# Expert rows scaled by their gate out of PSUM, scatter-added onto the residual in DRAM, and one DRAM copy as the program's end

## The chip, the cores and the metric

The program runs on one core of a Trainium2 chip. The metric is the device time of one launch in microseconds (us), as the median of the timed runs of the kernel. A profile comes from one profiled execution, whose span runs from its first to its last instruction.

## The reference, cut to what matters

One decoder layer over 512 tokens of width 1024 in float32. A token mixer gives the residual stream `x` (called x2 in the kernel), and a mixture of 32 experts, four for each token, is added to it:

```python
x = x + merged @ w_o[l]
hf = rms_norm(x, ffn_norm_g[l]).reshape(b * s, d)
logits = (h @ w_router + b_router).astype(jnp.float32)
top_val, top_idx = lax.top_k(logits, TOP_K)            # 4 of 32
gate = jax.nn.softmax(top_val, axis=-1)
# per expert, on blocks of 128 rows:
gu = xb @ w_gate_up[e] + b_gate_up[e]                   # 1024 -> 2048
act = g * jax.nn.sigmoid(SWIGLU_ALPHA * g) * (lin + 1.0)
y = act @ w_down[e] + b_down[e]                         # 1024 -> 1024
x = x + einsum('tk,tkd->td', gate, y_assign)            # sum of a token's four rows, each by its gate
```

## The kernel before

**Mixer.** The first third of the program (lines 958 to 1304) computes attention, convolution and memory branches for all 512 tokens, with weights in 1 MB tiles through a ring of SBUF slots. It ends with x2 (4 tiles of 128 tokens x 1024) in SBUF and its normed copy hf.

**Routing** (`routing_act`, `routing_pe`, `routing_dve`, the start of `routing_pool`). For each of the four token tiles t, ScalarE (ACT) stores hf to a DRAM scratch `hf_d` (line 514) and copies its transpose out of PSUM (line 517); TensorE (PE) makes logits, VectorE (DVE) takes the top four of each token and counts each choice's place within its expert. A pair of one-hot matrices per token tile and choice, `slot_is` (token to slot, line 771) and `row_at` (expert column times row number, line 772), multiplied on PE and summed over the 16 pairs (line 633), gives a table of 128 slots x 128 columns (a column is one block of 128 slots of one expert; columns 0 to 31 are the first blocks): which row stands in which slot. DVE turns it into `row` (token*4 + choice; 2^20 more where a slot is empty, line 776) and `tok` (row shifted right by 2, line 777). Then it scales the exponentials into the gates `gw` (line 784).

**Experts.** `iterations` runs a body for experts 0, 1, 2 by hand, 3 to 31 in a loop, and a last one. A 128-slot block is computed for each expert, though about 64 slots hold a token. In body(e):

- SP (the SyncE queue) loads eight 1 MB gate-up tiles of expert e and four down tiles of expert e-1 through the six slots of `ring` (lines 456, 458). It may load a tile when DVE has made the low part of the tile six before it.
- ACT rounds each tile to its high part `eh` (line 505, four buffers, each free when PE is done with the tile four before). DVE subtracts to the low part `el` (line 732). PE multiplies (xh,eh), (xh,el), (xl,eh): 96 matmuls for gate-up (line 661), 48 for down (line 677).
- POOL (GpSimd) gathers the tokens of expert e+1 from `hf_d` into `xg` with an indirect DMA (line 889). PE transposes them (line 641), ACT and DVE split them into `xh` (line 532) and `xl` (line 789). Empty slots are out of bounds and skipped.
- ACT copies the down result of expert e-2 out of PSUM into `yo` (line 550), and POOL scatters its 128 rows to `y_scratch`, a DRAM array of 2048 rows, at the numbers in `row` (line 894), empty slots skipped again. A scatter waits for the one before it to have landed.

**The end.** After the last scatter has landed SP loads `y_scratch` back as 16 tiles `yg` of 512 KB (line 486), DVE adds each, times its gate, onto x2 (line 855, four chained additions for each token tile), and SP stores each finished tile (line 490).

What sets the order is each engine's own instruction stream with waits on semaphores, as written. SP's queue, ACT's queue and POOL's software queue feed the same 16 DMA engines.

Of the kernel before, what the change touches and what calls it, by code (L numbers as in the profile page):

```python
# [16 lines left out]
F32 = mybir.dt.float32  # L17
# [146 lines left out]
def build(nc, a, out, stop_after_mixer=False):  # L164
    with ExitStack() as ctx:
# [6 lines left out]
        def sem(name):  # L172
            return ctx.enter_context(nc.semaphore(name))
# [81 lines left out]
        row = sb("row", [P, COLS], U32, 205)  # L255
        gw = sb("gw", [P, NT, TOPK], F32, 206.25)
# [5 lines left out]
        yg = sb("yg", [P, NT, TOPK, D], F32, 64)  # L262
# [27 lines left out]
        rowf = rcols(1152 + COLS, NT * TOPK)  # L290
        i8 = sb("i8", [P, NT, 8], U32, 193)
        rows = sb("rows", [P, NT * TOPK], U32, 193.375)
        lgT = sb("lgT", [E, SEQ], F32, 138)
        emptyf = oneh.rearrange("p x e -> p (x e)")[:, 0:COLS]
        slot_is = sb("slot_is", [P, NT * TOPK, P], F32, 154)
# [6 lines left out]
        y_d = nc.dram_tensor("y_scratch", (SEQ * TOPK, D), F32).ap()  # L302
# [95 lines left out]
        yg_in = [sem(f"yg_in{x_}") for x_ in range(NT * TOPK)]  # L398
        summed = sem("summed")
# [3 lines left out]
        SLOT = SIDE + 1  # L403
        ROUTE = SIDE
# [33 lines left out]
        def experts_sync(sp_):  # L438
# [45 lines left out]
            for t in range(NT):  # L484
                for k in range(TOPK):
                    sp_.dma_start(yg[:, t, k, :], y_d.rearrange("(t p k) d -> t k p d", p=P, k=TOPK)[t, k]).then_inc(yg_in[t * TOPK + k], 16)

            for t in range(NT):
                sp_.wait_ge(summed, 1 + t)
                sp_.dma_start(out[0][t * P:(t + 1) * P, :], x2[:, t, :]).then_inc(out_done, 16)  # L490
            sp_.wait_ge(out_done, 16 * NT)

        def routing_act(act):
# [18 lines left out]
            for t in range(NT):  # L512
                act.wait_ge(hf_done, t + 1)
                act.dma_start(hf_d[t * P:(t + 1) * P, :], hf[:, t, :]).then_inc(hf_out, 16)
                act.wait_ge(hf_turned, t + 1)
# [11 lines left out]
            i_.then_inc(gexp_done, 1)  # L527

# [16 lines left out]
            def save_y(e, used):  # L545
                act.wait_ge(e_used, used)
                if not (isinstance(e, int) and e == 0):
                    act.wait_ge(y_out, e * 16)
                for z_ in range(2):
                    i_ = act.activation(yo[:, 512 * z_:512 * z_ + 512], ps[:, 4 + z_, :], ACT.Copy)  # L550
                i_.then_inc(dn_free, 1)

# [24 lines left out]
            with act.If(many > BLK):  # L577
                with act.Fori(1, E * (NBLK - 1) + 1) as b:
# [11 lines left out]
                    for z_ in range(2):  # L590
                        i_ = act.activation(yo[:, 512 * z_:512 * z_ + 512], ps[:, 4 + z_, :], ACT.Copy)
                    i_.then_inc(more_y, 1)

        def routing_pe(pe):
# [39 lines left out]
            mm.then_inc(slots_done, 1)  # L634

# [57 lines left out]
            turn_x(0)  # L693
            pe.wait_ge(picks_ready, 1)
# [34 lines left out]
        def routing_dve(dve, link):  # L729
# [6 lines left out]
            link(dve.tensor_scalar(rowf, rows[:, :], 1.0, None, ALU.add))  # L736
# [37 lines left out]
            dve.wait_ge(slots_done, 1)  # L774
            link(dve.tensor_scalar(emptyf, ps[:, SLOT, 0:COLS], 0.5, float(NEVER), ALU.is_lt, ALU.mult))
            link(dve.scalar_tensor_tensor(row[:, :], ps[:, SLOT, 0:COLS], -1.0, emptyf, ALU.add, ALU.add))
            dve.tensor_scalar(tok[:, :], row[:, :], TOPK.bit_length() - 1, None, ALU.logical_shift_right).then_inc(tok_ready, 1)
# [7 lines left out]
            link(i_)  # L785
            def x_lo(e):
# [65 lines left out]
            for t in range(NT):  # L852
                for k in range(TOPK):
                    dve.wait_ge(yg_in[t * TOPK + k], 16)
                    i_ = dve.scalar_tensor_tensor(x2[:, t, :], yg[:, t, k, :], gw[:, t, k:k + 1], x2[:, t, :], ALU.mult, ALU.add)  # L855
                    if k < TOPK - 1:
                        link(i_)
                i_.then_inc(summed, 1)

# [616 lines left out]
```

## Time and profile before

| what | value |
|---|---|
| median of three timed runs | 1835.73 us (1834.42 to 1838.1) |
| span of the profiled execution | 1831.0 us |
| median less span | 4.7 us |
| mixer and routing, start to the first expert matmul | 0 to 636.6 us |
| experts | 636.6 to 1798.6 us |
| from the last scatter's landing to the end | 1798.6 to 1831.0 us |
| PE, DVE, ACT busy | 94%, 78%, 59% of the span |
| DMA moved | 481.64 MB |

The device time of the profiled execution is not listed apart from its span; the timed runs are other executions, so the difference of 4.7 us stands for what lies around the span. In what follows "share" of the DMA is the mean busy share of the core's 16 DMA engines, PEclk the granted clock of TensorE (1.0 is 2.4 GHz), and an arrow names what ended an idle time.

### The profile page before, as it was taken

The numbers are of one execution on the slowest core, as the hardware profiler recorded it, in microseconds if no ns is written. First come the engines' busy times: TensorE is split into PE (matmuls) and PEld (weight loads), VectorE is DVE, ScalarE is ACT, GpSimd is POOL, SyncE is SP. The second block draws the span as 40 slices with busy tenths as digits, with TensorE's granted clock in tenths as the row PEclk, the third lists the DMA queues.
The fourth block names the chain that finished last, engine by engine and source line by source line (L and its number), as shares of the span: only waits on it lengthen the run. The fifth ranks groups of instructions, "written<-read, shape, count | busy, mean of one in ns | idle before, by whom it ended". The sixth has DMA issues, their size and how long they took to land.

```text
span 1831.0 us, 22041 instructions
## 1 busy us (share of the span) xinstructions
PE 1715.4 (94%) x7826; PEld 1386.0 (76%) x7826; DVE 1425.6 (78%) x1124; ACT 1084.4 (59%) x965; POOL 224.5 (12%) x186
## 2 busy tenths in 40 slices
PE   6999999989997589999999999999999999999991
PEld 5777766668885478888888888888888888888871
DVE  5672543344449679999999999999999999999994
ACT  6443243461232267777777767777777777777770
POOL 2000000000017101121111112111111211121110
PEclk9999999899998799999999999999999999999996
DMA  7222211103252279999999989998999999899966
GB/s 241 93 92 92 69 47 46 46 24 115 92 168 113 82 269 374 354 371 371 378 350 365 380 358 359 370 381 350 361 384 372 355 370 384 348 366 377 375 243 235
DMA packets 107913, 481.64 MB, mean 263 GB/s; under 512 B 13057, under 2 KB 13057, under 8 KB 75009
## 3 DMA queue, kind: packets, MB, share of 16 engines
q1 hardware_dynamic: 96544, 458.26, 65.2%
q0 software_dynamic: 10752, 20.75, 3.2%
q10 hardware_dynamic: 576, 2.10, 0.3%
q8 instruction: 26, 0.43, 0.1%
q14 instruction: 15, 0.11, 0.0%
HBM read 477.38 MB, written 20.97 MB: 272 GB/s over the span
## 4 chain that ended last, share of the span: by engine, by line
PE 87%; DVE 7%; ACT 3%; issue 1%; DMA 1%; POOL 0%; SPq 0%; DVEq 0%; POOLq 0%; ACTq 0%
PE ps L661 38%; PE ps L677 19%; PE ps L1138 18%; PE ps L648 2%; PE ps L641 2%; PE ps L655 2%; PE ps L1187 1%; PE ps L1199 1%; PE ps L1210 1%; PE ps L670 1%; DVE braw L1372 1%; DMA yg<-y_scratch 1%; DVE wl L1265 1%; DVE x L855 1%; PE ps L1149 1%
## 5 line engine op out<-in xcount | busy, mean ns | idle before, releaser
L732 DVE TENSOR_TENSOR el<-ring,eh 128x2048 fp32r<-128x2048 f32 x384 | 862.3, 2285 | 74.4 <-ACT eh L505 74.4
L505 ACT ACTIVATE eh<-ring 128x2048 fp32r<-128x2048 f32 x384 | 730.1, 1921 | 183.9 <-PE ps L661 152.3
L661 PE MATMUL ps<-eh,xh 128*128 128x512 f32 x1024 | 282.0, 397 | 0.8 <-DVE xl L789 0.8
L661 PE MATMUL ps<-el,xh 128*128 128x512 f32 x1024 | 274.5, 390 | 0.0
L661 PE MATMUL ps<-eh,xl 128*128 128x512 f32 x1024 | 274.1, 389 | 0.0
L661 PEld LDWEIGHTS ps<-eh,xh 128*128 128x128 f32 x1024 | 193.4, 189 | 44.5 <-DVE xl L789 1.7
L661 PEld LDWEIGHTS ps<-el,xh 128*128 128x128 f32 x1024 | 192.8, 188 | 40.3
L661 PEld LDWEIGHTS ps<-eh,xl 128*128 128x128 f32 x1024 | 192.5, 188 | 40.0
L677 PE MATMUL ps<-eh,ah 128*128 128x512 f32 x512 | 165.0, 404 | 0.0
L1265 DVE TENSOR_TENSOR wl<-ring,wh 128x2048 fp32r<-128x2048 f32 x40 | 91.6, 2290 | 91.2 <-ACT wh L995 91.2
L1138 PE MATMUL ps<-hh,wh 128*128 128x512 f32 x384 | 159.4, 415 | 0.0
L677 PE MATMUL ps<-el,ah 128*128 128x512 f32 x512 | 158.2, 390 | 0.0
L677 PE MATMUL ps<-eh,al 128*128 128x512 f32 x512 | 158.2, 390 | 0.0
L1138 PE MATMUL ps<-hh,wl 128*128 128x512 f32 x384 | 152.5, 397 | 0.0
L1138 PE MATMUL ps<-hl,wh 128*128 128x512 f32 x384 | 152.3, 397 | 0.0
L893 POOL COPY now<-row 128x1 uint32 (+1 forms) x32 | 12.5, 390 | 918.9 <-ACT yo L550 918.9
L995 ACT ACTIVATE wh<-ring 128x2048 fp32r<-128x2048 f32 x40 | 76.3, 1909 | 77.8 <-PE ps L1138 77.7
L677 PEld LDWEIGHTS ps<-eh,ah 128*128 128x128 f32 x512 | 96.6, 189 | 22.4 <-DVE al L796 0.2
L677 PEld LDWEIGHTS ps<-el,ah 128*128 128x128 f32 x512 | 96.5, 189 | 20.7
L677 PEld LDWEIGHTS ps<-eh,al 128*128 128x128 f32 x512 | 96.4, 188 | 20.2
L550 ACT ACTIVATE yo<-ps 128x512 f32<-128x512 f32 x64 | 34.7, 594 | 117.6 <-PE ps L677 117.6
L1138 PEld LDWEIGHTS ps<-hh,wl 128*128 128x128 f32 x384 | 74.0, 193 | 17.3 <-issue 2.4
(264 smaller groups left out, 2006.3 us busy)
## 6 DMA issues: line engine op xcount, KB each, us to landing
ring<-in_w_gate_up_dram SPq DMA_DIRECT2D x256, 1024.0 KB, 7.9
ring<-in_w_down_dram SPq DMA_DIRECT2D x128, 1024.0 KB, 7.6
ring<-in_w_in_dram SPq DMA_DIRECT2D x26, 1024.0 KB, 5.1
yg<-y_scratch SPq DMA_DIRECT2D x16, 512.0 KB, 11.2
ring<-in_w_mem_kv_dram SPq DMA_DIRECT2D x4, 1024.0 KB, 6.6
ring<-in_w_o_dram SPq DMA_DIRECT2D x4, 1024.0 KB, 5.0
xm<-in_x_dram SPq DMA_DIRECT2D x4, 512.0 KB, 10.5
ring<-in_w_br_sb_dram SPq DMA_DIRECT2D x2, 1024.0 KB, 4.9
```

The costliest lines, as they stand in the source:

```text
L505: act.activation(eh[:, n % BUFS, :], ring[:, n % SLOTS, :], ACT.Copy).then_inc(w_hi, 1)
L550: i_ = act.activation(yo[:, 512 * z_:512 * z_ + 512], ps[:, 4 + z_, :], ACT.Copy)
L641: mm = pe.transpose(ps[:, 6 + k // 4, (k % 4) * P:(k % 4 + 1) * P], xg[:, k * P:(k + 1) * P], ident[:, :])
L648: mm = pe.transpose(ps[:, 6 + k // 4, (k % 4) * P:(k % 4 + 1) * P], ac[:, k * P:(k + 1) * P], ident[:, :])
L655: pe.matmul(ps[:, n, :], pick[:, bass.ds(e * P, P)], ebias[:, 512 * n:512 * n + 512], start=True, stop=False)
L661: mm = pe.matmul(ps[:, n, :], x_[:, k, :], w_[:, k % BUFS, 512 * n:512 * n + 512], start=False, stop=(k == GU - 1 and z_ == 2))
L670: pe.matmul(ps[:, 4 + n, :], pick[:, bass.ds(e * P, P)], ebias[:, 2 * FF + 512 * n:2 * FF + 512 * n + 512], start=True, stop=False)
L677: mm = pe.matmul(ps[:, 4 + n, :], x_[:, 2 * m + kk, :], w_[:, m % BUFS, FF * kk + 512 * n:FF * kk + 512 * n + 512], start=False, stop=(m = ...
L732: dve.tensor_tensor(el[:, n % BUFS, :], ring[:, n % SLOTS, :], eh[:, n % BUFS, :].bitcast(F32), ALU.subtract).then_inc(w_lo, 1)
L995: act.activation(split(n)[0], ring[:, s, :], ACT.Copy).then_inc(w_hi, 1)
L1138: mm = pe.matmul(chunk(g, c), lhs, rhs, start=(t == 0 and k == 0 and z_ == 0), stop=(t == last and k == 3 and z_ == 2))
L1265: dve.tensor_tensor(lo, ring[:, n % SLOTS_MIX, :], hi.bitcast(F32), ALU.subtract).then_inc(w_lo, 1)
```

## The change

The gate is applied before the scatter and not after it, so the four rows of a token can be added in DRAM:

- A second table, `gslot`, says which gate belongs to each slot. It is made as the first: 16 one-hot matrices on DVE (`row_at` is written again, now with the gate), 16 matmuls on PE into a free PSUM bank, one copy. ACT waits for it before its first expert body, PE before the first expert's matmuls.
- ACT's copy of a down result takes `gslot`'s column of that expert as its scale.
- ACT stores x2 to a DRAM array `acc_d` of 512 + 128 rows during routing: four stores, and a fifth that fills the 128 extra rows.
- `row` now holds the token number. An empty slot p gets row 512 + p, and is written there instead of being skipped. `tok` is computed straight from the table.
- The scatter adds in DRAM (`compute_op=ALU.add`) onto `acc_d`.
- `yg`, its 16 loads, the 16 DVE additions and the four stores are gone. SP copies `acc_d`'s first 512 rows to the output in one DMA.

```diff
@@ experts_sync
-            for t in range(NT):
-                for k in range(TOPK):
-                    sp_.dma_start(yg[:, t, k, :], y_d.rearrange("(t p k) d -> t k p d", p=P, k=TOPK)[t, k]).then_inc(yg_in[t * TOPK + k], 16)
-
-            for t in range(NT):
-                sp_.wait_ge(summed, 1 + t)
-                sp_.dma_start(out[0][t * P:(t + 1) * P, :], x2[:, t, :]).then_inc(out_done, 16)
-            sp_.wait_ge(out_done, 16 * NT)
+            sp_.dma_start(out[0], acc_d[0:SEQ, :]).then_inc(out_done, 16)
+            sp_.wait_ge(out_done, 16)
@@ routing_act
                 act.dma_start(hf_d[t * P:(t + 1) * P, :], hf[:, t, :]).then_inc(hf_out, 16)
+                act.dma_start(acc_d[t * P:(t + 1) * P, :], x2[:, t, :]).then_inc(acc_in, 16)
                 act.wait_ge(hf_turned, t + 1)
...
             i_.then_inc(gexp_done, 1)
+            act.dma_start(acc_d[SEQ:SEQ + P, :], x2[:, 0, :]).then_inc(acc_in, 16)
...
-                    i_ = act.activation(yo[:, 512 * z_:512 * z_ + 512], ps[:, 4 + z_, :], ACT.Copy)
+                    i_ = act.activation(yo[:, 512 * z_:512 * z_ + 512], ps[:, 4 + z_, :], ACT.Copy, scale=gslot[:, bass.ds(e, 1)])
                 i_.then_inc(dn_free, 1)
+
+            act.wait_ge(gslot_ready, 1)
@@ routing_pe
             mm.then_inc(slots_done, 1)
+            for x_ in range(NT * TOPK):
+                pe.wait_ge(gate_at_ready, x_ + 1)
+                mm = pe.matmul(ps[:, GSLOT, 0:COLS], slot_is[:, x_, :], row_at[:, x_, :], start=(x_ == 0), stop=(x_ == NT * TOPK - 1))
+            mm.then_inc(gslot_summed, 1)
...
             turn_x(0)
+            pe.wait_ge(gslot_ready, 1)
@@ routing_dve
-            link(dve.tensor_scalar(rowf, rows[:, :], 1.0, None, ALU.add))
+            dve.tensor_scalar(rowf, rows[:, 0:NT * TOPK], 1.0, None, ALU.add)
+            link(dve.tensor_scalar(dumpf, rows[:, NT * TOPK:NT * TOPK + 1], 1.0, None, ALU.add))
...
             dve.wait_ge(slots_done, 1)
+            dve.tensor_scalar(dumpf_at, ps[:, SLOT, 0:COLS], 0.5, dumpf, ALU.is_lt, ALU.mult)
             link(dve.tensor_scalar(emptyf, ps[:, SLOT, 0:COLS], 0.5, float(NEVER), ALU.is_lt, ALU.mult))
-            link(dve.scalar_tensor_tensor(row[:, :], ps[:, SLOT, 0:COLS], -1.0, emptyf, ALU.add, ALU.add))
-            dve.tensor_scalar(tok[:, :], row[:, :], TOPK.bit_length() - 1, None, ALU.logical_shift_right).then_inc(tok_ready, 1)
+            dve.scalar_tensor_tensor(tok[:, :], ps[:, SLOT, 0:COLS], -1.0, emptyf, ALU.add, ALU.add).then_inc(tok_ready, 1)
+            dve.scalar_tensor_tensor(row[:, :], ps[:, SLOT, 0:COLS], -1.0, dumpf_at, ALU.add, ALU.add)
...
             link(i_)
+            for x_ in range(NT * TOPK):
+                dve.tensor_scalar(row_at[:, x_, :], iotaf, tif[:, x_:x_ + 1], gw[:, x_ // TOPK, x_ % TOPK:x_ % TOPK + 1],
+                                  ALU.is_equal, ALU.mult).then_inc(gate_at_ready, 1)
+            dve.wait_ge(gslot_summed, 1)
+            dve.tensor_copy(gslot[:, :], ps[:, GSLOT, 0:COLS]).then_inc(gslot_ready, 1)
...
-            for t in range(NT):
-                for k in range(TOPK):
-                    dve.wait_ge(yg_in[t * TOPK + k], 16)
-                    i_ = dve.scalar_tensor_tensor(x2[:, t, :], yg[:, t, k, :], gw[:, t, k:k + 1], x2[:, t, :], ALU.mult, ALU.add)
...
@@ routing_pool
-                pool.indirect_dma_start(y_d[:, :], bass.IndirectOffsetOnAxis(ap=now[:, 1:2], axis=0), yo[:, :], None,
-                                        bounds_check=column + (SEQ * TOPK - 1), oob_is_err=False).then_inc(into, 16)
+                pool.indirect_dma_start(acc_d[:, :], bass.IndirectOffsetOnAxis(ap=now[:, 1:2], axis=0), yo[:, :], None,
+                                        bounds_check=column + (SEQ + P - 1), oob_is_err=True, compute_op=ALU.add).then_inc(into, 16)
...
             gather(0, xg_in)
+            pool.wait_ge(acc_in, 16 * (NT + 1))
...
-            pool.iota(rows[:, :], pattern=[[TOPK * P, NT], [1, TOPK]], base=0, channel_multiplier=TOPK).then_inc(rmade, 1)
+            after(pool.iota(rows[:, 0:NT * TOPK], pattern=[[P, NT], [0, TOPK]], base=0, channel_multiplier=1))
+            pool.iota(rows[:, NT * TOPK:NT * TOPK + 1], pattern=[[1, 1]], base=SEQ, channel_multiplier=1).then_inc(rmade, 1)
```

Where it moves instructions. On ACT, at the end of routing, before the change (eh is the high part of a weight tile, gw the exponentials, xh the high part of the gathered tokens; x_66 is x2; the semaphores that a row waits for stand in brackets):

```order
L509 ACTIVATE lgT<-ps 32x128 [waits logitT_done]
L526 ACTIVATE gw,small<-rt,small 128x4 [waits best_ready]
L526 ACTIVATE gw,small<-rt,small 128x4 x3
L505 ACTIVATE eh<-ring 128x2048 [waits w_in3]
L532 ACTIVATE xh<-ps 128x512 [waits x_turned]
```

and in the change:

```order
L506 ACTIVATE lgT<-ps 32x128 [waits logitT_done]
L524 ACTIVATE gw,small<-rt,small 128x4 [waits best_ready]
L524 ACTIVATE gw,small<-rt,small 128x4 x3
L526 DMA acc_scratch<-x_66 128x1024
L502 ACTIVATE eh<-ring 128x2048 [waits w_in3,gslot_ready]
L531 ACTIVATE xh<-ps 128x512 [waits x_turned]
```

The fourth weight tile of expert 0 now stands behind the gate table, and the first xh stands behind that tile.

On DVE, between the last one-hot pair and the first low part of the gathered tokens (xl), before:

```order
L775 TENSOR_SCALAR rt<-ps 128x128
L776 SCALAR_TENSOR_TENSOR row<-ps,rt 128x128
L777 TENSOR_SCALAR tok<-row 128x128
L779 TENSOR_REDUCE rt<-ps 128x1
L780 CAST most<-rt 128x1
L782 RECIPROCAL small<-small 128x4
L784 TENSOR_SCALAR gw<-gw,small 128x4 x4
L732 TENSOR_TENSOR el<-ring,eh 128x2048
L789 TENSOR_TENSOR xl<-ps,xh 128x512 x2
```

and in the change:

```order
L782 TENSOR_SCALAR rt<-ps,rt 128x128
L783 TENSOR_SCALAR rt<-ps 128x128
L784 SCALAR_TENSOR_TENSOR tok<-ps,rt 128x128
L785 SCALAR_TENSOR_TENSOR row<-ps,rt 128x128
L787 TENSOR_REDUCE rt<-ps 128x1
L788 CAST most<-rt 128x1
L790 RECIPROCAL small<-small 128x4
L792 TENSOR_SCALAR gw<-gw,small 128x4 x4
L795 TENSOR_SCALAR row_at<-rt,gw 128x128 x16
L798 COPY gslot<-ps 128x128
L738 TENSOR_TENSOR el<-ring,eh 128x2048
L802 TENSOR_TENSOR xl<-ps,xh 128x512 x2
```

Sixteen one-hot matrices and a copy out of PSUM have come between the gates and the low part of the fourth tile; tok now comes ahead of row.

On SP, the end of the program, before:

```order
L486 DMA yg<-y_scratch 128x1024 x16
L490 DMA out_dram<-x_66 128x1024 x4
```

and in the change, where the one DMA names 32 pieces of 16384 elements (64 KB each):

```order
L487 DMA out_dram<-acc_scratch 32x16384
```

## Rows read from the trace of the kernel before

**Rows 1.** The page: the span.

```profile
span 1831.0 us, 22041 instructions
```

**Rows 2.** Chain that ended last, the end: start us, us, what.

```profile
1795.43 3.21 DMA y_scratch<-yo,now
...
1799.70 0.35 SPq L486
...
1805.17 11.55 DMA yg<-y_scratch
...
1825.96 1.28 DVE x L855
```

**Rows 3.** A stretch of the end: length, PE, PEld, DVE, ACT, POOL busy, then PEclk, DMA share, GB/s.

```profile
1817.00:1827.00 10.00, 0.00 (x0) 0.00 (x0) 9.69 (x8) 0.00 (x0) 0.00 (x0) 0.50 0.99 403
```

**Rows 4.** One stretch of experts, columns as in rows 3: engines busy, PEclk, DMA share, GB/s.

```profile
1000.00:1500.00 500.00, 500.00 (x2324) 411.66 (x2323) 471.44 (x281) 371.24 (x267) 75.91 (x56) 1.00 0.94 367
```

**Rows 5.** DMA issues: count, KB each, median us from issue to landing.

```profile
hf_scratch<-hf ACTq DMA_DIRECT2D x4, 512.0 KB, 2.8
ring<-in_w_gate_up_dram SPq DMA_DIRECT2D x256, 1024.0 KB, 7.9
y_scratch<-yo,now POOLq DMA_INDIRECT x32, 6.7
```

**Rows 6.** DMA of 1796.5 to 1799 us, the last scatter alone, 40 slices of 62.5 ns.

```profile
GB/s 0 0 0 0 0 0 0 66 459 3 460 66 0 524 0 459 66 0 394 0 328 66 0 393 0 262 66 0 0 0 0 0 0 0 0 0 0 0 0 0
DMA packets 144, 0.23 MB, mean 90 GB/s; under 512 B 89, under 2 KB 89, under 8 KB 144
q0 software_dynamic: 144, 0.23, 23.7%
```

**Rows 7.** DMA of 1055 to 1060 us: gate-up tiles alone.

```profile
DMA packets 288, 2.09 MB, mean 418 GB/s; under 512 B 33, under 2 KB 33, under 8 KB 33
q1 hardware_dynamic: 288, 2.09, 101.2%
```

**Rows 8.** DMA of 1060 to 1063 us, 40 slices of 75 ns.

```profile
GB/s 437 219 219 109 328 219 109 218 218 219 109 0 109 109 0 0 0 109 0 0 0 0 0 0 0 0 0 0 0 0 0 0 0 0 0 0 0 0 218 437
```

**Rows 9.** Timelines of ACT, then of DVE, in one expert's stretch: start us, us, instruction.

```profile
1026.55 1.08 ACT L550 ACTIVATE yo<-ps 128x512 f32<-128x512 f32 x2 [3.61 <-PE ps L677]
...
1036.39 1.92 ACT L505 ACTIVATE eh<-ring 128x2048 fp32r<-128x2048 f32 x1 [0.57 <-PE ps L661]
...
1062.29 1.08 ACT L550 ACTIVATE yo<-ps 128x512 f32<-128x512 f32 x2 [3.60 <-PE ps L677]
...
1023.74 4.48 DVE L732 TENSOR_TENSOR el<-ring,eh 128x2048 fp32r<-128x2048 f32 x2
```

**Rows 10.** Timelines of ACT, PE's weight loads and DVE at the end of routing.

```profile
595.80 0.33 ACTq L514 DMA_DIRECT2D hf_scratch<-hf  x1
...
612.88 1.89 ACT L505 ACTIVATE eh<-ring 128x2048 fp32r<-128x2048 f32 x1
...
616.19 4.36 PEld L633 LDWEIGHTS ps<-row_at,slot_is 128*128 128x128 f32 x20 [4.05 <-DVE row_at L772]
...
622.97 0.30 PEld L633 LDWEIGHTS ps<-row_at,slot_is 128*128 128x128 f32 x2 [0.16 <-DVE row_at L772]
...
624.78 0.62 DVE L784 TENSOR_SCALAR gw<-gw,small 128x4 f32<-128x4 f32 x4
```

**Rows 11.** Chain that ended last, from the table to the first expert.

```profile
624.15 0.24 DVE tok L777
...
626.02 6.01 DMA xg<-hf_scratch,now
...
632.16 1.95 PE ps L641 x8
...
634.14 1.09 ACT xh L532 x2
...
635.26 1.30 DVE xl L789 x2
```

More of the change, by code:

```diff
@@ L255, in build @@
         row = sb("row", [P, COLS], U32, 205)
+        gslot = sb("gslot", [P, COLS], F32, 196)
         gw = sb("gw", [P, NT, TOPK], F32, 206.25)
@@ L261, in build @@
         af = sb("af", [P, KD, P], F32, 182)
-        yg = sb("yg", [P, NT, TOPK, D], F32, 64)
         def cols(a0, n):
@@ L290, in build @@
         rowf = rcols(1152 + COLS, NT * TOPK)
+        dumpf = rcols(1152 + COLS + NT * TOPK, 1)
         i8 = sb("i8", [P, NT, 8], U32, 193)
-        rows = sb("rows", [P, NT * TOPK], U32, 193.375)
+        rows = sb("rows", [P, NT * TOPK + 1], U32, 193.375)
         lgT = sb("lgT", [E, SEQ], F32, 138)
         emptyf = oneh.rearrange("p x e -> p (x e)")[:, 0:COLS]
+        dumpf_at = oneh.rearrange("p x e -> p (x e)")[:, COLS:2 * COLS]
         slot_is = sb("slot_is", [P, NT * TOPK, P], F32, 154)
@@ L301, in build @@
         hf_d = nc.dram_tensor("hf_scratch", (SEQ, D), F32).ap()
-        y_d = nc.dram_tensor("y_scratch", (SEQ * TOPK, D), F32).ap()
+        acc_d = nc.dram_tensor("acc_scratch", (SEQ + P, D), F32).ap()
         gain_in, small_in = sem("gain_in"), sem("small_in")
@@ L397, in build @@
                              "more_w", "more_turn"))
-        yg_in = [sem(f"yg_in{x_}") for x_ in range(NT * TOPK)]
-        summed = sem("summed")
+        acc_in = sem("acc_in")
+        gate_at_ready, gslot_summed, gslot_ready = sem("gate_at_ready"), sem("gslot_summed"), sem("gslot_ready")
         SIDE = BANK["o0", 0]
@@ L403, in build @@
         SLOT = SIDE + 1
+        GSLOT = SIDE + 2
         ROUTE = SIDE
@@ L590, in routing_act @@
                     for z_ in range(2):
-                        i_ = act.activation(yo[:, 512 * z_:512 * z_ + 512], ps[:, 4 + z_, :], ACT.Copy)
+                        i_ = act.activation(yo[:, 512 * z_:512 * z_ + 512], ps[:, 4 + z_, :], ACT.Copy, scale=gslot[:, bass.ds(b + (E - 1), 1)])
                     i_.then_inc(more_y, 1)
@@ L850, in routing_dve @@
                     dve.tensor_tensor(ac[:, :], lc[:, :], sg[:, :], ALU.mult).then_inc(more_act, 1)
-            for t in range(NT):
-                for k in range(TOPK):
-                    dve.wait_ge(yg_in[t * TOPK + k], 16)
-                    i_ = dve.scalar_tensor_tensor(x2[:, t, :], yg[:, t, k, :], gw[:, t, k:k + 1], x2[:, t, :], ALU.mult, ALU.add)
-                    if k < TOPK - 1:
-                        link(i_)
-                i_.then_inc(summed, 1)
         def routing_pool(pool):
```

## The prediction

> **What bounds the kernel now.** I read the page first, for the span of 1831.0 us [rows 1], then the chain that ended last, then windows of the DMA, then timelines. The end of the chain shows what follows the last expert: the last scatter lands 3.21 us after its issue, at 1798.64, SP begins the loads at 1799.70, and DVE's last addition ends at 1827.24 [rows 2]. In that stretch the DMA engines are full, at 403 GB/s and a share of 0.99 [rows 3]: 8.39 MB of loads and 2.10 MB of stores bound it. So 32.4 us lie between the last scatter's landing and the end.
>
> Among the experts PE is busy 500 of 500 us at full clock [rows 4]. Nothing on another engine costs time there as long as it comes before PE asks. The near bound is the DMA: share 0.94 at 367 GB/s [rows 4].
>
> **The end.** Gone are 16 loads, 16 additions and 4 stores. What is left is the last scatter, SP's 1.06 us from its landing to the first issue [rows 2], and one copy of 2.10 MB from DRAM to DRAM. No row shows such a copy. Its fixed part is 1.4 us: the store of 512 KB lands in 2.8 us [rows 5], of which 0.52 MB at about 385 GB/s (16 engines at 4096 bytes in 0.17 us, below) is 1.36. If the engines' pace sets it, the data take 2.10 MB / 385 GB/s = 5.4 us, 6.9 in all. If the bytes read and the bytes written count against one DRAM rate of about 400 GB/s, they take 10.9 us, 12.3 in all. The lower end would ask some 770 GB/s of DRAM, nearly twice what any row has, so I stay near the upper one: 10.5 us. That the DMA names 32 pieces of 64 KB lets it spread over the 16 engines.
>
> The last scatter takes 1.2 us longer (next part): it lands at 1799.85, the copy is issued at 1800.9 and lands at 1811.4. From the end of DVE's last addition the span before had 3.8 us left; the store's issue is some 0.35 and its landing 2.8 [rows 5], so 0.6 us lie behind a landing. That gives 1812.0 instead of 1831.0: **-19.0 us**, with bounds of -23.8 (scatter as before, copy 6.9) and -16 (copy 12.3, scatter 2.6 us longer). The Trainium skill (DMA: Bandwidth & Descriptors, Latency and other measured facts) gives 214 GB/s in each direction as the full rate of a DRAM-to-DRAM copy. By it the copy would take 9.8 + 1.4 = 11.2 us and the term be 18.3; no run yet shows it.
>
> **The scatters among the experts.** This term has both signs. The last scatter stands alone: 144 packets, 89 of them empty slots and markers, so 55 rows of 4 KB, and 23.7% of 16 engines over 2.5 us is 9.5 engine-us, 0.17 us a row [rows 6]. The slices with traffic, 20 of 62.5 ns, last 1.25 us. That is 7 to 8 engines at work and not 16: eight engines carry the live rows, up to 8 each, since the live slots are the low ones. In the change every scatter writes all 128 rows, the empty ones on the other half of the engines (which have room, having had no live row), and each row is read, added and written.
>
> How long an accumulating row takes no row shows. Below it is bounded by the plain 0.17 us. Two reads of 4 KB on one engine are like one packet of 8 KB: 255 of them take 101.2% of 16 engines over 5 us, 0.32 us each [rows 7]. I take 0.32, since the price of a packet goes by its bytes in both rows; above, 0.5 us (two reads and a write that don't overlap, three times 0.17). The Trainium skill (Collectives: The Full Stack, The bandwidth ceiling) says that a reducing DMA pays two source reads on one ring and no cycles for the addition, with a measured ratio of 1.93; by it a row costs 0.33 us.
>
> So on the loaded engines a scatter grows by 8 x (0.32 - 0.17) = 1.2 us. What covers that is the pause in which the DMA has nothing to do: near 1062 us 20 slices of 75 ns show no traffic [rows 8], 1.5 us, of which the packets that began just before still take 0.3, so 1.2 are free. I take it as the pause of every expert. Lateness of single tiles is covered too: the slot of the seventh tile is freed at about 1026.0, ACT takes that tile at 1036.4 [rows 9], and a load lands in 7.9 us [rows 5], so 2.4 us are to spare before ACT, and more before PE. The growth of 1.2 just fits the pause. I count 0 to 0.1 us for each of the 30 scatters that run beside loads, **+1 us**. If the cover is gone, each further 0.1 us for a row costs 0.8 us an expert, 24 us in all.
>
> The scale on ACT's copy costs nothing: ACT idles 3.6 us just before [rows 9]. A scatter lands in 6.7 us [rows 5] and still has most of an expert's 35.7 us (from one such copy to the next [rows 9]) to land.
>
> **Routing.** ACT issues four more DMAs at about 0.33 us each [rows 10]. Three are issued while ACT computes or waits; I count 0.3 us for the first. The x2 stores land long before they are needed, at the second gather. The table of gates is the longer piece. Before, the gates are ready at 625.4 [rows 10]; the added and moved instructions around tok cancel to 0.2 us, so the first gate matrix is there at 625.95. A matrix costs PE two weight loads, 0.22 us each when cold (20 in 4.36 us) and 0.15 when warm [rows 10]. PE has idled over 2 us, so nine cold pairs and seven warm ones take 4.0 + 2.1 = 6.1 us, and the table is copied out at 632.6. Meanwhile the gather lands at 632.0 [rows 11], so PE's transposes start at 632.3 instead of 632.16. The late one is ACT: the fourth weight tile, done since 614.8 before, now stands behind the table and ahead of xh: 632.6 + 1.9 = 634.5. DVE's low part of it (2.24 us [rows 9]) ends at 636.9, and only then can DVE start xl, which it started at 635.26 before [rows 11]. PE waits for xl: +1.6 us. Together **+1.9 us**, bounds 0 (a warm PE) and +4 (all pairs cold, both DMA issues in the way). The small instructions added on POOL and DVE at the start of routing lie beside waits.
>
> **Sum.** 1831.0 - 19.0 + 1.0 + 1.9 = 1814.9 us of span. The profiled execution's own time isn't listed; the median of the runs is 4.7 above its span, so 1819.6 us.
>
> **The rivals.**
> - *The DMA becomes the bound.* An accumulating row costs more than 0.32 us, the pause is used up, loads fall behind and PE waits in every expert. For it speaks that the cover is 1.2 us of 35.7. Against it: the two known prices go by bytes alone, and the other engines have room. The rest of the change gains 17.1 us, 0.57 for each of 30 scatters, so it turns slower from a row of 0.17 + (1.2 + 0.57) / 8 = 0.39 us on. At 0.45 us the growth is 8 x 0.28 - 1.2 = 1.04 us an expert, +31 in place of the +1, and the last scatter is 1 us longer: about 1851. Chance 0.29, of which 0.06 is still faster and 0.05 within the noise. Its far end is that rows don't overlap at all and each waits out the fixed 1.4 us: 8 of them are 11.2 us, 8.6 more than plain rows and the pause take, +260. Chance 0.02, since the rows of a plain scatter do overlap (8 of them in 1.25 us [rows 6]). The Trainium skill (DMA: Bandwidth & Descriptors, Two DMAs through the same engine are not ordered) tells of read-modify-write packets that read before the one ahead has written, so they would overlap too.
> - *Accumulating is free and the copy runs at the engines' pace.* Then the end gains 23.8 and the scatters cost nothing: 1831.0 - 23.8 + 1.9 + 4.7 = 1813.8. Chance 0.13.
> - *The copy doesn't spread.* If its pieces go to one engine, 2.10 MB at 24 GB/s take 87 us in place of 10.5: about 1896. The 32 pieces speak against it; chance 0.03.
>
> **How the numbers follow.** The forecast, 1814 to 1827 by its bounds (the end -16 to -23, the scatters 0 to 3, routing 0 to 4), has 0.53. About 0.2% (3.7 us) is what a measurement can tell from no change. Faster: 0.53 + 0.13 + 0.06 = 0.72. Within: 0.05. Slower: 0.18 + 0.02 + 0.03 = 0.23. The range runs from 1813 to 1850: below it lies half of the second rival, above it the upper part of the first and the 0.05 of the far cases.
>
> **What would show it.** Right: PE busy without a gap from the fourth expert on, DMA share near 1.0 with a pause of a few tenths, the copy at 9 to 12 us, xl starting behind the fourth tile. Wrong: PE or ACT waiting for a load of the ring in every expert, an expert's period above 35.8 us where it was 35.74, a scatter alone lasting over 3 us of traffic, or a first expert matmul at 641 us or later.

## The result and the profile after

| what | before | change |
|---|---|---|
| median of the timed runs | 1835.08 us (four runs, 1828.26 to 1838.1) | 1812.84 us (four runs, 1812.71 to 1815.88) |
| ratio of change to before | | 0.9889, 95% interval 0.9867 to 0.9911 |
| span of the profiled execution | 1831.0 us | 1811.1 us |
| time of the profiled execution | not listed | 1812.82 us |

The change is faster by 1.1%. The time of 1812.84 us lies 6.8 below the predicted 1819.6 and 0.2 below the low end of the range.

The page of the change: the span, the scaled copy out of PSUM (line, engine, operation, count, busy, mean ns, idle before it), and two groups of DMA issues (count, KB, us to landing).

```profile
span 1811.1 us, 22113 instructions
...
L549 ACT ACTIVATE yo<-ps,gslot 128x512 f32<-128x512 f32 x64 | 40.5, 683 | 120.1 <-PE ps L682 120.1
...
ring<-in_w_gate_up_dram SPq DMA_DIRECT2D x256, 1024.0 KB, 8.9
...
acc_scratch<-x ACTq DMA_DIRECT2D x5, 512.0 KB, 5.5
```

A gate-up tile lands in 8.9 us where it took 7.9 [rows 5]. Whether that costs anything must be read at PE. The window of 1000 to 1500 us in the change, columns as in [rows 4]:

```profile
1000.00:1500.00 500.00, 500.00 (x2324) 411.61 (x2323) 471.46 (x281) 374.06 (x266) 76.03 (x56) 1.00 0.98 374
```

PE is busy 500 of 500 us again. The DMA share rose from 0.94 to 0.98. The waits of the engines between 700 and 1780 us (who waited for what: us in all, times, longest):

```profile
ACT eh L502 <- PE ps L666: 129.5, 180, 0.9
...
DVE el L738 <- ACT eh L502: 58.1, 61, 1.5
```

No wait for a load of the ring is among the groups. So the slower landing stays inside its cover.

The last scatter of the change, alone, 40 slices of 150 ns:

```profile
GB/s 0 0 0 0 0 0 0 27 410 0 0 82 55 164 82 109 55 218 218 191 246 164 246 191 246 191 218 218 109 55 0 0 0 0 0 0 0 0 0 0
DMA packets 144, 0.52 MB, mean 87 GB/s; under 512 B 16, under 2 KB 16, under 8 KB 144
...
q0 software_dynamic: 144, 0.52, 56.7%
...
acc_scratch<-yo,now POOLq DMA_INDIRECT x1, 6.0
```

It is the counterpart of [rows 6]. Of 16 engines over 6 us 56.7% are 54.4 engine-us, for 128 rows 0.425 us each, where a plain row took 0.17. The traffic lasts 23 slices, 3.5 us, and the scatter lands after 6.0.

The end: SP's queue, then the DMA of 1802 to 1811.1 us, then one record of the program's closing line 165 on POOL (count, duration in ns, start).

```profile
1802.12 0.62 SPq L487 DMA_DIRECT2D out_dram<-acc_scratch  x1
```

```profile
q1 hardware_dynamic: 48, 2.10, 61.8%
...
out_dram<-acc_scratch SPq DMA_DIRECT2D x1, 8.6
```

```profile
L165 POOLq DRAIN  x1: 6562/6562/6562, 1802.1 to 1802.1; - x1
```

The copy lands in 8.6 us. Its 32 pieces take 61.8% of 16 engines over 9.1 us, 90 engine-us or 2.8 us each, two in turn on every engine. The drain of POOL lies beside it; it comes up again below.

The chain from the table of slots to the first expert, the counterpart of [rows 11]:

```profile
623.18 5.48 PE ps L638 x32
...
628.68 0.30 DVE gslot L798
...
629.00 1.92 ACT eh L502
...
630.95 2.29 DVE el L738
633.24 1.21 DVE xl L802 x2
...
634.49 24.76 PE ps L666 x96
```

**Where the 19.9 us of span went**, by instructions that both traces have:

| stretch | before | change | difference |
|---|---|---|---|
| start to the first hf on DVE (the mixer, untouched) | 585.49 | 581.80 | -3.7 |
| first hf to the first slot_is on DVE | 30.11 | 30.93 | +0.8 |
| first slot matmul to first expert matmul on PE | 616.19 to 636.60 | 613.33 to 634.49 | +0.75 |
| first expert matmul to ACT's last yo | 1156.69 | 1158.24 | +1.5 |
| ACT's last yo to the end | 1793.29 to 1831.0 | 1792.73 to 1811.1 | -19.3 |

From the first slot_is on DVE to the first slot matmul on PE it is 0.6 us in both. The first and fourth are not the change's. The +1.5 lies in the first expert alone: from its first matmul to ACT's first yo 68.15 us before and 69.54 after, while 29 later experts take 35.75 us each in both (704.75 to 1741.48, 704.03 to 1740.85). Eight other runs below have this stretch of code as the change has it: seven take 67.6 to 68.0 us, one (empty slots skipped) 69.55. The granted clock of the first 10.5 us goes with it: 0.73 in the change and in that one, 0.84 to 0.86 in the seven, 0.81 before. PE had stood idle 4.1 us ahead of it in all nine, so that idle time alone does not make the difference.

### The profile page after: what moved, and what is told of

It reads as the page before. It is cut to its first block, busy times and chain, and to the rows that moved or that the text cites. A ratio compares the mean times of both kernels' runs of the same rounds, so it can differ in the third digit from the quotient of the medians.

```text
span 1811.1 us, 22113 instructions
## 1 busy us (share of the span) xinstructions
PE 1716.9 (95%) x7858; PEld 1389.0 (77%) x7858; DVE 1409.8 (78%) x1127; ACT 1089.9 (60%) x965; POOL 224.2 (12%) x187
## 4 chain that ended last, share of the span: by engine, by line
PE 88%; DVE 7%; ACT 3%; issue 1%; POOL 0%; ACTq 0%; DVEq 0%; POOLq 0%
PE ps L666 39%; PE ps L682 19%; PE ps L1144 18%; PE ps L653 2%; PE ps L660 2%; PE ps L646 1%; PE ps L1193 1%; PE ps L1205 1%; PE ps L1216 1%; PE ps L675 1%; DVE braw L1378 1%; DVE wl L1271 1%; PE ps L1155 1%; DVE el L738 0%; PE ps L1164 0%
## 5 line engine op out<-in xcount | busy, mean ns | idle before, releaser
L898 POOL COPY now<-row 128x1 uint32 (+1 forms) x32 | 6.2, 193 | 918.5 <-ACT yo L549 918.5
L549 ACT ACTIVATE yo<-ps,gslot 128x512 f32<-128x512 f32 x64 | 40.5, 683 | 120.1 <-PE ps L682 120.1
L1144 PEld LDWEIGHTS ps<-hh,wh 128*128 128x128 f32 x384 | 73.7, 192 | 17.0 <-issue 2.4
```

The source lines that it names most:

```text
L1144: mm = pe.matmul(chunk(g, c), lhs, rhs, start=(t == 0 and k == 0 and z_ == 0), stop=(t == last and k == 3 and z_ == 2))
```

## The experiments

Two theories stand against each other. **A**: an accumulating row (one that the DMA adds onto what stands in DRAM) keeps its DMA engine busy for the whole 0.43 us, and what hides it is spare time of the engines, larger than the forecast had it; the copy goes at the engines' pace. **B**: most of the extra time of a row is waiting behind DRAM, so it takes little from the loads; the copy is limited by the bytes read and written together. Each expectation gives what the two make of that run. "Last yo to the end" is the stretch of the last line of the table above: 18.4 us in the change, and 17.9 to 18.2 in four other runs that end as it does.

### The same scatters without the addition

```diff
-  bounds_check=column + (SEQ + P - 1), oob_is_err=True, compute_op=ALU.add).then_inc(into, 16)
+  bounds_check=column + (SEQ + P - 1), oob_is_err=True).then_inc(into, 16)
```

> The changed kernel with a plain scatter: all 128 rows are written to the same places, nothing is added, so a token keeps x2 or one expert row and not the sum. Theory A (an accumulating row costs the DMA engine its packet time, 0.43 us alone against 0.17 plain, and in the loop this is covered): the last scatter's traffic shrinks from 3.5 to 1.4 us, so the span falls by 2.1 us, an expert's period stays 35.75 us, loads land in about 8.1 us instead of 8.9, and the DMA share among the experts falls from 0.98 to about 0.95. Rival B (accumulating already costs PE time somewhere in the loop): the span falls by over 4 us, and the stretch from the first to the last expert matmul gets shorter.

Measured: 1814.34 us, ratio 0.9887 (0.987 to 0.9903), the same as the change's. This kernel leaves out the addition, so its output is not the layer's. The last scatter alone, in a window of 5 us:

```profile
q0 software_dynamic: 144, 0.52, 25.9%
...
acc_scratch<-yo,now POOLq DMA_INDIRECT x1, 3.4
out_dram<-acc_scratch SPq DMA_DIRECT2D x1, 8.4
```

That is 20.7 engine-us for 128 rows, 0.16 us each, landed in 3.4 us. The addition thus costs 0.26 us a row, 2.6 us at the end of the program (last yo to the end 15.6, by 2.8 shorter), and in the middle nothing: an expert takes 35.73 us. The share of 1000 to 1500 us is 0.95, against 0.98 with the addition, and a gate-up tile lands in 8.1 us. The rows' longer time does occupy the engines, as A has it, and it is hidden.

### Every accumulating scatter twice

A second scatter of the same rows goes to a second scratch array ahead of the first; `yo` waits for both.

```diff
+  pool.indirect_dma_start(acc2_d[:, :], bass.IndirectOffsetOnAxis(ap=now[:, 1:2], axis=0), yo[:, :], None,
+                          bounds_check=column + (SEQ + P - 1), oob_is_err=True, compute_op=ALU.add).then_inc(y2_out, 16)
   pool.indirect_dma_start(acc_d[:, :], ...
```

> The changed kernel with each scatter issued twice, first onto a second DRAM array that is never read (and starts with unset values). Theory A (packet time is engine time): a second scatter takes 8 x 0.37 to 0.43 us = 3.0 to 3.4 us on every engine, the pauses are nearly used up at a share of 0.98, so the DMA becomes the bound and the period grows from 35.75 to 38 to 39 us, 70 to 95 us in all, plus 3.5 us at the end. Rival B (an accumulating packet mostly waits, and packets of the loads pass meanwhile): the period grows by less than 1 us, under 30 us in all, and the DMA share reads above 1.0.

Measured: 1865.5 us, ratio 1.0169 (1.0139 to 1.0199). The window of 1000 to 1500 us, then the wait that has come in between 700 and 1780 us:

```profile
1000.00:1500.00 500.00, 484.62 (x2221) 390.92 (x2220) 452.76 (x271) 359.84 (x257) 108.14 (x70) 1.00 1.01 372
```

```profile
ACT eh L504 <- DMA ring<-in_w_down_dram: 175.5, 114, 4.7
```

PE loses 15.4 of 500 us, the share is full, and ACT waits for down tiles, up to 4.7 us (and six times, 7.2 us in all, for gate-up tiles). An expert takes 37.17 us on average: the first two 35.7 to 35.9, the others 36.6 to 38.1, with 37.3 as their mean. The two last scatters:

```profile
q0 software_dynamic: 288, 1.05, 61.5%
```

Over 10 us that is 98.4 engine-us, 0.384 us a row back to back, and their traffic lasts some 6.1 us, 2.6 more than one's. So 2.6 us were added an expert and 1.4 show. Both theories miss the size: B had under 36.75 us an expert, A had 38 to 39. B is out as it stood: scatters do take time from the loads once the engines are full. A is right in kind, with a step of 1.4 us where it had 2.3 to 3.3.

### A second scatter, plain

The same edit without `compute_op` on the added scatter: half the added engine time, the same number of rows.

> As the run with each scatter issued twice, but the added scatter is a plain one onto the second array. Theory A (the room left on the DMA engines after one accumulating scatter is about 1.15 us an expert, since a second one of 2.65 us lengthened the period by 1.5; a plain one takes 8 x 0.16 = 1.3 us): the period grows by 0.1 to 0.3 us, 3 to 9 us in all. Rival B (what lengthened the period was the latency of the accumulating rows or their landing late for the next scatter, not engine time): the period stays 35.75, or grows by over 1 us because any second scatter does it.

Measured: 1846.06 us, ratio 1.0055 (1.0034 to 1.0075).

```profile
1000.00:1500.00 500.00, 492.10 (x2255) 397.88 (x2256) 457.78 (x272) 362.44 (x258) 105.72 (x70) 1.00 1.00 377
```

```profile
ACT eh L504 <- DMA ring<-in_w_down_dram: 142.6, 103, 4.1
```

An expert takes 36.63 us on average, 0.9 more (1.0 from the fourth expert on). Neither theory had this. Nearest is the last case of B, that any second scatter costs about 1 us. Its other reason, scatters that land late for the next one, is out: they land in 11.1 us of the 36.6. A plain scatter adds 1.3 us on a loaded engine, an accumulating one 2.6; they cost 0.9 and 1.4. That is no straight line from a fixed spare. In both the wait is at a down tile. Both runs add 128 packets of 4 KB an expert, so how much goes by the number of packets and how much by the time that they keep an engine is not shown. What the runs do show is where the room ends: within one plain scatter of where the change stands.

### Empty slots skipped

```diff
-  dve.scalar_tensor_tensor(row[:, :], ps[:, SLOT, 0:COLS], -1.0, dumpf_at, ALU.add, ALU.add)
+  dve.scalar_tensor_tensor(row[:, :], ps[:, SLOT, 0:COLS], -1.0, emptyf, ALU.add, ALU.add)
...
-  bounds_check=column + (SEQ + P - 1), oob_is_err=True, compute_op=ALU.add).then_inc(into, 16)
+  bounds_check=column + SEQ, oob_is_err=False, compute_op=ALU.add).then_inc(into, 16)
```

> The changed kernel with empty slots out of bounds and skipped, so only the live rows (some 64 of 128) accumulate. Theory A (a row's price is the engine's own, and eight engines hold the live rows): the last scatter's traffic stays at 3.5 us, the period stays 35.75, the time stays within 1 us of the changed kernel's, the DMA share falls to 0.96. Rival B (the price of 0.43 us comes from 16 engines together pressing on DRAM): with eight engines a row takes under 0.35 us, the last scatter's traffic 2.8 us or less, and the span falls by 0.7 us or more.

Measured: 1817.94 us, ratio 0.9912 (0.9895 to 0.9929), whose interval overlaps the change's; an expert takes 35.73 us. The median is 5.1 us above the change's 1812.84, where A had 1; its trace is 5.6 us later at the first hf already, ahead of which nothing was edited. The last scatter alone, in a window of 6 us:

```profile
DMA packets 144, 0.23 MB, mean 38 GB/s; under 512 B 89, under 2 KB 89, under 8 KB 144
...
q0 software_dynamic: 144, 0.23, 25.1%
...
acc_scratch<-yo,now POOLq DMA_INDIRECT x1, 5.9
```

55 rows for 24.1 engine-us are 0.44 us each, and the traffic lasts 3.4 us as with 128 rows. A gate-up tile lands in 8.9 us as with 128 rows (8.1 with plain ones), though the DMA share of 1000 to 1500 us is 0.95 and not 0.98. The price goes by the row and by the engine that carries it, not by how many rows reach DRAM in all. The 73 rows written for empty slots are free, as the prediction said.

### A second copy at the end

```diff
+  sp_.dma_start(copy_d[:, :], acc_d[0:SEQ, :]).then_inc(out_done, 16)
   sp_.dma_start(out[0], acc_d[0:SEQ, :]).then_inc(out_done, 16)
-  sp_.wait_ge(out_done, 16)
+  sp_.wait_ge(out_done, 32)
```

> The changed kernel with the final copy preceded by a second copy of the same 2.10 MB to a scratch array, on the same queue. It adds the data time of one copy without the fixed part. Theory A (engines' pace as for loads, 385 GB/s): +5.4 us, and the single copy's 8.6 us are 5.4 of data and 3.2 fixed. Rival B (reads and writes share one DRAM rate of 400 GB/s): +10.9 us.

Measured: 1824.13 us, ratio 0.9947 (0.993 to 0.9963); last yo to the end 24.8 us, 6.4 more than in the change and 6.9 more than in the shortest run with its end. SP's queue, then the issues with their landing:

```profile
1804.37 0.59 SPq L488 DMA_DIRECT2D copy_scratch<-acc_scratch  x1
1805.00 0.57 SPq L489 DMA_DIRECT2D out_dram<-acc_scratch  x1
```

```profile
copy_scratch<-acc_scratch SPq DMA_DIRECT2D x1, 9.1
out_dram<-acc_scratch SPq DMA_DIRECT2D x1, 14.3
```

So 2.10 MB cost 6.4 to 6.9 us, 304 to 328 GB/s copied, and the fixed part of the copy of 8.6 us is 1.7 to 2.2. That lies between A (5.4) and B (10.9), nearer A: reads and writes together go at over 600 GB/s, so DRAM does not count them against 400. The Trainium skill (DMA: Bandwidth & Descriptors, Latency and other measured facts) has 214 GB/s in each direction as the full rate of its DRAM-to-DRAM copies, of tiles of 128 rows of 16 KB; by it this copy would have taken 9.8 us for the data. The measurement differs and decides.

### The change again, unedited

It shows how far two runs of one program lie apart.

> The changed kernel once more, unchanged, beside the next three on one chip. Both theories expect 1812 to 1816 us, a ratio of 0.987 to 0.991 to the kernel before, an expert's period of 35.75 us, and 18.4 us from ACT's last copy out of PSUM to the end of the span. What the stretch ahead of the routing takes is not touched by the change, and is expected to wander by a few us from one execution to the next.

Measured: 1818.06 us (1812.9 to 1821.34), ratio 0.9915 (0.99 to 0.993), span of the profiled run 1811.2, last yo to the end 18.0. The median is 2 us above what both theories expected and the ratio just outside. Of nine runs of this program over both occasions the median is 1815.88. The first slot matmul starts between 612.8 and 622.2 us over all the runs here, whatever was edited behind it: the mixer's own wander of some us is most of what separates two executions.

### The gate table off the way of PE and ACT

The table goes to the bank of the router's logits, PE no longer waits for its copy, and ACT waits for it at its first scaled copy instead of at its first tile.

```diff
-        GSLOT = SIDE + 2
+        GSLOT = LOGIT
@@ save_y
+                if isinstance(e, int) and e == 0:
+                    act.wait_ge(gslot_ready, 1)
@@ routing_act
-            act.wait_ge(gslot_ready, 1)
@@ routing_pe
-            pe.wait_ge(gslot_ready, 1)
```

> The changed kernel with the gate table off the path: it is summed in another PSUM bank, PE no longer waits for it ahead of the first expert, and ACT waits for it only ahead of its first scaled copy, so the fourth weight tile goes ahead of it again. Theory A (the first expert starts late because xl stands behind the fourth tile's low part, which stands behind the table): from the first slot matmul to the first expert matmul 18.5 to 19.5 us instead of 21.2, the span 1.7 to 2.7 us less. Rival B (the gather's landing sets the start, and the table merely fills the time before it): no change beyond 0.5 us.

Measured: 1815.34 us, ratio 0.9892 (0.9876 to 0.9909). The chain:

```profile
632.09 5.39 PE ps L638 x32
...
637.51 0.29 DVE gslot L797
637.80 2.20 DVE el L737
640.00 1.21 DVE xl L801 x2
...
641.25 3.87 PE ps L666 x10
```

ACT's tile has left the chain. From the first slot matmul to the first expert matmul it is 19.01 us against 21.16, as A had it. The 2.15 us are too few to show in the ratio, since the slot matmul itself came at 622.24, 8.9 later than in the change: 7.1 of it stand ahead of the first hf, and 1.8 between the first hf and slot_is, where the granted clock was 0.70 against 0.77. The table's 32 matmuls stay on the chain.

Yet 19.01 us is also less than the 20.41 of the kernel before, which has no such table. There the first gather set the start: it landed 15.8 us after the first slot matmul, and PE, idle for 8.7 us, took 1.95 us for the transposes [rows 11]. In the change it lands after 13.6 us, since POOL spends 1.15 us on issuing it and not 2.72 (why is not shown), and the transposes take 1.04 us right behind the table. The table keeps PE 1.5 us past that landing; no run moves the transposes ahead of it.

### The x2 stores behind the exponentials

```diff
                 act.dma_start(hf_d[t * P:(t + 1) * P, :], hf[:, t, :]).then_inc(hf_out, 16)
-                act.dma_start(acc_d[t * P:(t + 1) * P, :], x2[:, t, :]).then_inc(acc_in, 16)
...
             i_.then_inc(gexp_done, 1)
+            for t in range(NT):
+                act.dma_start(acc_d[t * P:(t + 1) * P, :], x2[:, t, :]).then_inc(acc_in, 16)
```

> The changed kernel with the four x2 stores issued together after the exponentials. Theory A (the four issues among ACT's copies of hfT, of 0.5 to 1.6 us each, delay the logits): from DVE's first hf to the first slot matmul 30.1 us as in the kernel before, instead of 30.95, the span 0.8 us less beside the wandering of the first stretch. Rival B (that 0.85 us is chance): 30.9 us again.

What it undoes stands in ACT's queue of the change, start, us, instruction:

```profile
587.71 0.35 ACTq L511 DMA_DIRECT2D hf_scratch<-hf  x1
588.10 1.06 ACTq L512 DMA_DIRECT2D acc_scratch<-x  x1
...
593.16 1.64 ACTq L512 DMA_DIRECT2D acc_scratch<-x  x1
```

The second DMA of a pair takes 0.48 to 1.64 us to issue, where one alone takes 0.33 to 0.38. Without the pairs the first copy of hf's transpose begins 6.37 us after hf instead of 7.41, so 1.04 us are gone. But from the first hf to the first slot_is it is 30.68 us instead of 30.93 (31.2 in the unedited repeat), as PE's transposes took 3.67 us in place of 3.36. Measured: 1817.3 us, ratio 0.9894 (0.9872 to 0.9917): 0.25 to 0.5 us reached the end of the stretch, some half of what A had, and nothing of it can be told in the time. Over all traces this stretch is 30.9 to 31.2 us in seven that store x2 as the change does and 32.8 in an eighth; with the stores late it is 30.68, 30.91 and 30.18. The gain is no larger than what one execution differs from the next.

### Straight to the output, without the copy

x2 and the scatters go to the output itself, with empty slots skipped since it has no extra rows.

```diff
-        acc_d = nc.dram_tensor("acc_scratch", (SEQ + P, D), F32).ap()
+        acc_d = out[0]
...
-            sp_.dma_start(out[0], acc_d[0:SEQ, :]).then_inc(out_done, 16)
-            sp_.wait_ge(out_done, 16)
```

> The changed kernel with x2 stored to the output itself, the scatters adding onto the output, empty slots skipped, and no copy at the end. Theory A (the copy and its issue are the path's end: 8.6 us to landing and 1 us ahead of it): from ACT's last copy to the end 9 us instead of 18.4, the span 9 to 9.5 us less. Rival B (scatter traffic to the output array costs more, or the program has to drain something the copy hid): less than 7 us gained.

Measured: 1815.41 us, ratio 0.9897 (0.988 to 0.9915). Last yo to the end is 16.3 us: 2.1 shorter and not 9.4 (1.6 against the shortest run with the copy). It is the second case of rival B, something that the copy hid. SP's wait at the end, then the record of POOL that it stands for:

```profile
SPq L165 <- PEq L165: 6.7, 1, 6.7
```

```profile
L165 POOLq DRAIN  x1: 6565/6565/6565, 1805.3 to 1805.3; - x1
```

The wait is put down to PE's queue, whose own drain took 0.07 us. What really ends it is POOL's closing drain, which starts 1.0 us after the last scatter's landing (1804.34) and takes 6.6 us. In the change it lay under the copy: 1802.05 to 1808.6, and the copy landed at 1810.7. Before the change it ran from 1799.6 for 7.1 us beside the loads. So the copy's 8.6 us are worth only what sticks out from under the drain, about 2 us.

### All three together, and then the last wait of POOL gone

The first combines the last three edits.

> Both at once (gate table off the path, scatters onto the output with no copy), and the x2 stores issued together after the exponentials and not among ACT's routing copies. Theory A: 9.3 + 2.2 + 0.8 = 12.3 us less than the changed kernel's span, about 1801 us, a ratio of 0.982 to the kernel before. Rival B (the pieces overlap, or the five stores beside the loads delay the first weights): 8 to 10 us less.

Measured: 1807.05 us (1804.39 to 1813.11), ratio 0.9845 (0.983 to 0.9861). Slot matmul to first expert matmul 17.98 us, last yo to the end 16.1. Neither 12.3 us less nor 8 to 10 is what the stretches add up to: 2.3 at the end, 3.2 ahead of the first expert and nothing in between the first hf and slot_is, 5.4 in all. Of the 3.2 us 1.1 are the table's matmuls, 4.34 us at a granted clock of 1.00 where the change has 5.48 at 0.69. The median is 11.0 below the repeat's and 5.8 below the change's first; what goes beyond 5.4 is wander.

The second also lets POOL go on to its drain without waiting for the last scatter's landing. SP still waits for that landing.

```diff
-            pool.wait_ge(y_out, 16 * E)
             pool.wait_ge(most_ready, 1)
```

> The run with gate table off the path, stores late and scatters onto the output, and in addition POOL no longer waits for its last scatter to land before it looks at the largest count and ends (SP still waits for it). In that run, as in the changed kernel, 6.6 us pass on POOL after its last instruction before the program can end, and there no copy covers them. Theory A (those 6.6 us are a fixed piece of POOL's own, begun when POOL is done): it begins some 5 us earlier, and the span ends 5 us earlier, 11 us after ACT's last copy out of PSUM instead of 16. Rival B (the piece lasts until POOL's DMAs have landed and some 6 us more): no gain.

Measured: 1805.66 us (1800.41 to 1809.7), ratio 0.9854 (0.9825 to 0.9882).

```profile
L165 POOLq DRAIN  x1: 8828/8828/8828, 1789.6 to 1789.6; - x1
```

```profile
SPq L165 <- PEq L165: 2.7, 1, 2.7
```

The drain starts with the scatter still on its way, takes 8.8 us in place of 6.6, and last yo to the end is 12.2 us, 3.9 shorter; A had 5. So it is no fixed piece, as A had it: it is 8.8 us here, 6.6 in the change, 5.5 and 4.8 in the runs with a second scatter. What sets its length is not shown. The medians of the two versions lie 6 and 7 us below the change's first and 9 and 10 below that of its nine runs. Which of the two is better the ratios cannot tell. What follows is that the end is set by the later of two things, the last landing and POOL's drain: in the change the copy's landing (1810.7 against 1808.6), in all runs without the copy the drain, even here, where it ends 3.6 us after the scatter has landed.

## Why the prediction was right and where it was wrong

**The end: the sum right, by two errors that cancel, which is luck.** Predicted -19.0, measured -19.3. The copy took 8.6 us and not 10.5: the step that stayed near "one DRAM rate of about 400 GB/s" was wrong, and the second copy shows 6.4 us for the data, 6.9 at most, nearer to the 5.4 of the engines' pace. The fixed part was 1.7 to 2.2 and not 1.4. The last scatter took 6.0 us to land and not 4.4, since the row was mis-sized (next point). SP's 1.06 us from landing to issue came again.

**The price of an accumulating row: wrong.** "I take 0.32, since the price of a packet goes by its bytes in both rows." It measured 0.43 us alone and 0.38 back to back, against 0.16 to 0.17 plain, so 2.4 to 2.6 times and not twice. The bound of 0.5 above held. One of the prediction's own signs of being wrong came with it: the last scatter has 3.5 us of traffic, where "over 3 us" was named. The Trainium skill (Collectives: The Full Stack, The bandwidth ceiling) has a reducing DMA pay two source reads, a ratio of 1.93 on its rings. The trace agrees that the addition is paid on the engine that carries the row, and its ratio here is higher.

**The cover: wrong, and it saved the forecast's sign, which is luck too.** "What covers that is the pause in which the DMA has nothing to do", 1.2 us. By that step a row of 0.43 us would have cost 8 x 0.26 - 1.2 = 0.9 us an expert, 27 us in all, and the break-even was put at 0.39. The row is above it, and an expert still takes 35.75 us. The cover was at least 2.0 us. The single pause near 1062 us was too small a sample: in 4-us windows of 40 slices, from 1000 to 1500 us, slices without any traffic add up to 27.5 us before and 14.8 in the change, 2.0 and 1.1 us an expert. So the pauses were not even used up, though a loaded engine carried 2.1 us more. Nor is the pause all the spare time: the share of 0.94 [rows 4] left 0.06 x 35.75 = 2.1 us an expert on the average engine. Also the loads' own packets took less of it as the scatters took more (90.0% of 1000 to 1500 us before, 87.9% after, for the same 176 MB), so part of what a packet's time shows on a full engine is waiting. And a load may be a full 1 us later (8.9 against 7.9) with 2.4 us to spare at ACT. Which of these carries how much is not settled; the second scatters cost 0.9 and 1.4 us where they added 1.3 and 2.6. The term of +1 us came out as 0.

So the first rival, the DMA as the bound, was closer than its outcome looks. Its price of 0.45 us a row was nearly right. What failed in it was the same cover. One plain scatter more an expert brings it about: 36.63 us an expert, 1846.06 us, slower than before.

The second rival had 1813.8 us, the nearest of all numbers to 1812.84, and that is luck. Its scatters do cost nothing in the loop, but accumulating is not free (0.43 us a row, 2.6 us at the end), and its end gains 23.8 where 19.3 were measured.

**Routing: right in sum, in other parts.** Predicted +1.9, measured +1.6. The gate table cost +0.75 where 1.6 stood: its pairs took 5.48 us and not 6.1, and the fourth tile and then xl stood behind it as described. Taking ACT's tile off the chain gave 2.15 us back, more than the table cost. The step that failed is "the gather lands at 632.0": it landed 2.2 us earlier, counted from the first slot matmul, so without that tile the start is earlier than before. The x2 stores cost +0.8 where 0.3 stood: the first pair of DMAs took 1.4 us to issue and not 0.66. How much of that +0.8 is the stores is not settled, as the edit that moved them brought back only 0.25 to 0.5.

**The scale on ACT: right.** A copy takes 683 ns against 594, with 3.7 us of idle ahead of it.

**From span to time: misread.** "The median of the runs is 4.7 above its span." This was taken for what lies around the span. The profiled execution of the change took 1.7 us more than its span, and in every later run that lists both it is 1.7 to 1.9 as well. Before's own profiled execution was then about 1832.7 us, and the other 3.0 of the 4.7 us are its distance below the median. Carried over, they suppose that the trace of the change lies as far below its median. In the first four runs it did not (1812.82 against 1812.84), in the repeat it lay further (1812.9 against 1818.06).

**What is left is chance.** The 6.8 us between 1819.6 and 1812.84 are three parts. The terms of the change are -19.3 + 0.8 + 0.75 = -17.7 against the predicted -16.1, which makes 1.6. In the change's trace the mixer came 3.7 us earlier and the first expert 1.5 later, 2.2 together. The distance from trace to median makes 3.0. The repeat's 1818.06 us lies 1.5 below the forecast and 17.9 below the 1835.98 of the kernel before beside it, as the terms have it.

## What to carry to other kernels

Spare time of the DMA engines is read from their share over a whole period and from how late a load may land, not from the visible pause in one period. Then test it by adding one more transfer: here the change fits at no cost, and one plain scatter more does not. When a transfer at the end of a program is to be removed, look first at what else ends there, drains included, since the gain stops at the next of them.

## What the runs showed of the hardware

- GpSimd's closing drain took 6.6 us in the change, 7.1 before it, 5.5 and 4.8 in the runs with a second scatter, and 8.8 us with a scatter still on its way; that of PE took 0.07. It starts when POOL's program is done. Every run here issues scatters from POOL, so how long it is without them is not shown. The view of waits names it as PE's queue.
- An accumulating row of 4 KB from SBUF to DRAM: 0.43 us of its engine alone, 0.38 back to back. The same row plain: 0.16 to 0.17.
- A contiguous copy of 2.10 MB from DRAM to DRAM: 6.4 to 6.9 us more for one more, 304 to 328 GB/s.
- A DMA of 512 KB issued on ACT's queue right behind another took 0.45 to 1.64 us, one by itself 0.33 to 0.38.
